# HGRN2 tile products in seven visits a group, each level raised whole by GpSimd

## The edit

The 24 steps are no longer spread over twelve slots. Each level's three blocks go one after the other in one burst, levels 0 and 1 in the same, so that there are seven bursts. `BURSTS` gives their places in k-steps of the projection (8 a unit): 16, 29, 42, 55, 68, 80 and 92, so that some stand inside a unit, between two k-steps of its sum. GpSimd raises a whole level by two operations over all 1152 tokens, where it took six, and starts when the third block's product is done. `ka` gets a third buffer, in the space of `hs_f`, so that the keys of all blocks of a level can be held at once. The places of ScalarE's key copies, of the merges on VectorE and of the block copies are given by tables. The matmuls themselves are the same.

```diff
-def level(i):
-
-    return i // NB, i % NB
-
-
-def steps_in(slot):
-    return [i for i in (2 * slot, 2 * slot + 1) if 0 <= i < NSTEP]
+BURSTS = {16: (0, 1), 29: (2,), 42: (3,), 55: (4,), 68: (5,), 80: (6,), 92: (7,)}
+KA_EARLY = {1: [(1, 0), (1, 1), (1, 2)], 3: [(2, 0), (2, 1), (2, 2)], 5: [(3, 1), (3, 2)],
+            6: [(4, 0), (4, 1), (4, 2)], 8: [(5, 0), (5, 1), (5, 2)]}
+KA_LATE = {4: [(3, 0)]}
+MERGES = {2: (0, 1), 4: (2,), 5: (3,), 7: (4,), 9: (5,)}
+KEEPS = {10: [(6, 2)], 12: [(7, 1), (7, 2)]}
...
         ka = [sb("ka", [P, BW], F32, hgrn_scope), ktok[3]]
         hs_f = sb("hs_f", [P, NC - 1, P], F32, hgrn_scope)
+        ka.append(hs_f[:, 3:6, :].rearrange("p c n -> p (c n)"))
...
-    up_ready = Count(sem("up_ready"), LEVELS * NB)
+    up_ready = Count(sem("up_ready"), LEVELS)
...
-            def project(g, t, b, hb, cols_n=P):
+            def project(g, t, b, hb, cols_n=P, between=None):
...
                 for k in range(KT):
+                    if between is not None and k > 0:
+                        levels_at(g, KT * between + k)
...
+            def levels_at(g, at):
+
+                for lv in BURSTS.get(at, ()):
+                    for b in range(NB):
+                        level_step(g, lv, b)
+
+            def level_step(g, lv, b):
+                i = step(lv, b)
+                if lv == 0:
+                    pe.wait_ge(q_ready, g * 3 + 1)
+                elif lv <= IN_BLOCK:
+                    pe.wait_ge(ka_ready.sem, ka_ready.at(g, i - NB + 1))
+                else:
+                    pe.wait_ge(up_ready.sem, up_ready.at(g, lv - 1))
+                if b == 0:
+                    if lv == 1 or lv == 4:
+                        pe.wait_ge(ms_read, g * NB + (2 if lv == 1 else 3))
+                    elif lv == 3 or lv == 5:
+                        pe.wait_ge(v_kept, g * NB + (2 if lv == 3 else 3))
+                    elif lv > IN_BLOCK:
+                        pe.wait_ge(lv_merged.sem, lv_merged.at(g, 1 if lv == 6 else 5))
+                for j in range(CB):
+                    c = b * CB + j
+                    s = 1 << (lv - 1) if lv else 0
+                    w = max(BS, s)
+                    for t in range(P // w):
+                        rows = slice(w * t, w * (t + 1))
+                        out = lv_out(lv, b)[rows, j * w:(j + 1) * w]
+                        own = slice(c * P + w * t, c * P + w * (t + 1))
+                        other = slice(c * P + w * (t ^ 1), c * P + w * ((t ^ 1) + 1))
+                        if lv == 0:
+                            last = pe.matmul(out, k_sum[:, own], q_t[:, own], start=True, stop=True)
+                        elif lv <= IN_BLOCK:
+                            last = pe.matmul(out.rearrange("p (n two s) -> p n two s", two=2, s=s),
+                                             ka[b][:, j * P + w * t:j * P + w * (t + 1)],
+                                             pairs(1, 2, s, c * P + w * t, w), start=True, stop=True)
+                        else:
+                            last = pe.matmul(out, (kf_t, kb_t)[t % 2][:, own], (qf_t, qb_t)[t % 2][:, other],
+                                             start=True, stop=True)
+                last.then_inc(lv_ready.sem, 1)
...
             def hgrn(g, k):
-                for i in steps_in(k):
...
-                    last.then_inc(lv_ready.sem, 1)
+                levels_at(g, KT * (k + 1))
                 for i in turns_in(k):
                     kind, b = TURNS[i]
                     if i == 0:
-                        pe.wait_ge(up_ready.sem, up_ready.at(g, LEVELS * NB))
+                        pe.wait_ge(up_ready.sem, up_ready.at(g, LEVELS))
...
-                    project(g, 6 + k // NB, k % NB, b_tile(k)[1])
+                    project(g, 6 + k // NB, k % NB, b_tile(k)[1], between=k)
...
+            def gather_keys(g, lv, b):
+
+                if lv == 1:
+                    act.wait_ge(q_ready, g * 3 + 3)
+                else:
+                    wait(up_ready, g, lv - 1)
+                s = 1 << (lv - 1)
+                act.activation(ka[b][:, :].rearrange("p (n two s) -> p n two s", two=2, s=s),
+                               pairs(0, 3, s, b * BW, BW), ACT.Copy).then_inc(ka_ready.sem, 1)
+
+            def hgrn_late(g, k):
+                for lv, b in KA_LATE.get(k, ()):
+                    gather_keys(g, lv, b)
...
-                    wait(lv_ready, g, i - 1)
-                    s = 1 << (lv - 1)
-                    act.activation(ka[i % 2][:, :].rearrange("p (n two s) -> p n two s", two=2, s=s),
-                                   pairs(0, 3, s, b * BW, BW), ACT.Copy).then_inc(ka_ready.sem, 1)
-                for i in steps_in(k - 1):
-                    lv, b = level(i)
-                    if lv <= IN_BLOCK or (lv, b) in ((6, 0), (6, 1), (7, 0)):
-                        continue
-                    wait(lv_ready, g, i + 1)
+                for lv, b in KA_EARLY.get(k, ()):
+                    gather_keys(g, lv, b)
+                for lv, b in KEEPS.get(k, ()):
+                    wait(lv_ready, g, step(lv, b) + 1)
...
+                    hgrn_late(g, k)
                     if k == 12:
                         load_states(g)
                     b_evac(g, k)
...
+                for lv in MERGES.get(k, ()):
+                    wait(lv_ready, g, step(lv, NB - 1) + 1)
...
-                if k in JOINS and k <= 4:
+                if k in JOINS and k <= 5:
...
-            def hgrn(g, k):
-                for i in steps_in(k):
-                    lv, b = level(i)
-                    if lv == 0:
-                        continue
+            def hgrn(g):
+                for lv in range(1, LEVELS + 1):
                     s = 1 << (lv - 1)
-                    n = BW // (2 * s)
-                    wait(lv_ready, g, i + 1)
+                    n = T // (2 * s)
+                    wait(lv_ready, g, step(lv, NB - 1) + 1)
                     if lv == 1:
                         pool.wait_ge(q_ready, g * 3 + 3)
-                    if lv == 2 and b == 0:
-                        wait(decay_ok, g, 1)
-                    if lv in (3, 4, 6) and b == 0:
-                        wait(decay_ok, g, {3: 2, 4: 3, 6: 4}[lv])
-                    if lv > 1:
-                        wait(up_ready, g, i - 2 * NB + 1)
+                    else:
+                        wait(up_ready, g, lv - 1)
+                    if lv in (2, 3, 4, 6):
+                        wait(decay_ok, g, {2: 1, 3: 2, 4: 3, 6: 4}[lv])
                     for upper in (0, 1):
-                        v = kq[:, 2 * upper:2 * upper + 2, blk(b)].rearrange(
+                        v = kq[:, 2 * upper:2 * upper + 2, :].rearrange(
                             "p a (n two s) -> p a n two s", two=2, s=s)[:, :, :, upper, :]
-                        other = b * BW // s + 1 - upper
-                        w = decays[lv - 1][:, :, other:other + 2 * n - 1:2].rearrange("p a (n s) -> p a n s", s=1)
+                        w = decays[lv - 1][:, :, 1 - upper::2].rearrange("p a (n s) -> p a n s", s=1)
                         ins = pool.tensor_tensor(v, v, w.broadcast_to([P, 2, n, s]), ALU.mult)
                     ins.then_inc(up_ready.sem, 1)
```

More of the change, by code:

```diff
@@ L700, in mixers, with step @@
     hrstd_ok, o_final, o_stored, soh_stored = sem("hrstd_ok"), sem("o_final"), sem("o_stored"), sem("soh_stored")
+    def step(lv, b):
+        return lv * NB + b
     def parts_at(k):
@@ L1150, in _ @@
             for k in range(8 * NB):
-                project(g, 6 + k // NB, k % NB, k % NB)
+                project(g, 6 + k // NB, k % NB, k % NB, between=k)
                 if k == 0:
@@ L1308, in hgrn @@
                                       ).then_inc(hs_loaded, 16)
-                for i in steps_in(k):
-                    lv, b = level(i)
-                    if lv == 0 or lv > IN_BLOCK:
-                        continue
-                    if lv == 1:
-                        act.wait_ge(q_ready, g * 3 + 3)
-                    else:
-                        wait(up_ready, g, i - 2 * NB + 1)
-                    wait(lv_ready, g, i - 1)
-                    s = 1 << (lv - 1)
-                    act.activation(ka[i % 2][:, :].rearrange("p (n two s) -> p n two s", two=2, s=s),
-                                   pairs(0, 3, s, b * BW, BW), ACT.Copy).then_inc(ka_ready.sem, 1)
-                for i in steps_in(k - 1):
-                    lv, b = level(i)
-                    if lv <= IN_BLOCK or (lv, b) in ((6, 0), (6, 1), (7, 0)):
-                        continue
-                    wait(lv_ready, g, i + 1)
+                for lv, b in KA_EARLY.get(k, ()):
+                    gather_keys(g, lv, b)
+                for lv, b in KEEPS.get(k, ()):
+                    wait(lv_ready, g, step(lv, b) + 1)
                     w = 1 << (lv - 1)
@@ L1689, in join_decays @@
                 if k == 4:
-                    wait(up_ready, g, NB)
+                    wait(up_ready, g, 1)
```

(8 more changed lines are left out.)

## What the kernel has to compute

```python
q = jax.nn.silu(hq)
log_f = jnp.logaddexp(jnp.log(lb3), jnp.log1p(-lb3) + jax.nn.log_sigmoid(u))
k = -jnp.expm1(log_f)
# inside a chunk, for every pair of tokens i >= j:
decay = jnp.exp(b[i] - b[j])            # b = cumsum of log_f
attn = jnp.einsum("bcihk,bcijhk,bcjhk->bcijh", qc, decay, kc)
o_intra = jnp.einsum("bcijh,bcjhv->bcihv", attn, vc)
```

## Where the time went without the edit

| | |
|---|---|
| median of three runs | 3015.77 us |
| profiled execution | 3016.74 us (span 3015.0 us) |
| TensorE (PE) busy | 2976.6 us, 99% |
| TensorE weight loads (PEld) busy | 2828.8 us, 94% |
| VectorE (DVE) busy | 1751.1 us, 58% |
| ScalarE (ACT) busy | 1351.2 us, 45% |
| GpSimd (POOL) busy | 942.8 us, 31% |
| GpSimd, the raises (L2033) | 291.2 + 59.3 us, 336 operations |
| GpSimd idle before the raises, released by TensorE L1025 and L1029 | 130.5 + 30.8 us and 5.4 us |
| granted TensorE clock, mean | 0.998 |

### Profiler output for the unedited kernel

How to read it: one execution, slowest core, us unless ns; L and a number is a source line. 1 busy time by engine, 2 the same in 40 slices (tenths; PEclk the granted TensorE clock), 3 DMA queues, 4 the chain that set the end, 5 groups by cost and what they waited for, 6 DMA issues and landing times. The chain is left out here.

```text
span 3015.0 us, 57464 instructions
## 1 busy us (share of the span) xinstructions
PE 2976.6 (99%) x22229; PEld 2828.8 (94%) x22229; DVE 1751.1 (58%) x3002; ACT 1351.2 (45%) x2650; POOL 942.8 (31%) x1086
## 2 busy tenths in 40 slices
PE   6999999999999999999999999999999999999999
PEld 5899999999999999999999999999999999998887
DVE  4746857668568476685784633344368445455554
ACT  6445456455554554555645542212243222224443
POOL 0024435246245353462353520000113343340110
PEclk9999999999999999999999999999999999999999
DMA  7723122122122221221222325442311322227653
GB/s 259 266 65 102 52 78 80 49 78 82 45 91 71 61 96 49 79 78 49 73 82 65 121 91 155 137 127 84 125 39 53 87 65 75 77 65 247 201 182 104
DMA packets 294016, 300.29 MB, mean 100 GB/s; under 512 B 13240, under 2 KB 254768, under 8 KB 293808
## 3 DMA queue, kind: packets, MB, share of 16 engines
q1 hardware_dynamic: 247968, 230.17, 24.6%
q10 hardware_dynamic: 45840, 67.27, 7.1%
HBM read 247.93 MB, written 49.46 MB: 99 GB/s over the span
## 5 line engine op out<-in xcount | busy, mean ns | idle before, releaser
L889 PE MATMUL bank<-h_hi,w_hi 128*128 128x384 f32 x2496 | 863.7, 346 | 0.0
L889 PE MATMUL bank<-h_hi,w_lo 128*128 128x384 f32 x2496 | 836.0, 335 | 0.0
L889 PE MATMUL bank<-h_lo,w_hi 128*128 128x384 f32 x2496 | 835.2, 335 | 0.0
L889 PEld LDWEIGHTS bank<-h_hi,w_hi 128*128 128x128 f32 x2496 | 469.0, 188 | 12.7 <-issue 7.3
L889 PEld LDWEIGHTS bank<-h_lo,w_hi 128*128 128x128 f32 x2496 | 469.4, 188 | 0.6
L889 PEld LDWEIGHTS bank<-h_hi,w_lo 128*128 128x128 f32 x2496 | 468.6, 188 | 0.0
L2033 POOL TENSOR_TENSOR kq<-kq,fg 128x384 f32<-128x384 f32 x288 | 291.2, 1041 | 161.3 <-PE bank L1025 130.5
L1562 DVE SCALAR_TENSOR_TENSOR acc<-bank,taps,acc 128x372 f32<-128x372 f32 (+5 forms) x512 | 249.1, 507 | 68.0 <-ACT acc L1189 56.6
L1277 ACT ACTIVATE cumb<-cumb,tok_g 128x128 f32<-128x128 f32 x576 | 176.0, 389 | 72.7 <-POOL cumb L1994 72.7
L2439 PE MATMUL bank<-a_hi,v_hi 128*128 128x384 f32 x480 | 160.9, 335 | 2.7 <-DVEq L3227 1.9
L1530 DVE TENSOR_TENSOR w_lo<-raw,w_hi 128x1024 fp32r<-128x1024 f32 x104 | 140.3, 1349 | 38.3 <-ACT w_hi L1170 38.3
(11 more groups left out here) (389 smaller groups left out, 6897.2 us busy)
## 6 DMA issues: line engine op xcount, KB each, us to landing
raw<-in_w_in SPq DMA_DIRECT2D x104, 512.0 KB, 4.1
raw<-in_ffn_w SPq DMA_DIRECT2D x78, 512.0 KB, 5.7
cumb<-cum_scratch SPq DMA_DIRECT2D x72, 512.0 KB, 6.1
ada_late<-in_ada_w SPq DMA_DIRECT2D x8, 2048.0 KB, 9.4
raw_d<-in_ffn_w SPq DMA_DIRECT2D x32, 512.0 KB, 5.4
small<-gate_scratch ACTq DMA_DIRECT2D x72, 192.0 KB, 2.4
hid_scratch<-small SPq DMA_DIRECT2D x20, 576.0 KB, 3.6
s_sum<-hid_scratch ACTq DMA_DIRECT2D x53, 192.0 KB, 3.7
```

Source lines behind the costliest of these rows:

```text
L889: last = pe.matmul(out, w[i][:, k, :], h[:, k, blk(hb)], start=(k == 0 and j == 0), stop=(k == KT - 1 and j == 2))
```

## Expected

The prediction took TensorE, busy 99% of the span, to bound the kernel. From 3015.8 us it took 12 us for fewer visits and added 7 us of stalls, giving 3011 us, range 2999 to 3027.

## Measured

Slower: a run takes 1.3% more time than it did.

The changed kernel takes 3053.07 us (median of four runs, 3051.12 to 3058.11), the kernel before 3015.14 us in the same comparison: ratio 1.0129, interval 1.0116 to 1.0141. It is slower by 38 us.

A forecast was written before the change was run, and what follows sets the result against it.

The forecast's parts named there:

- What the seven visits save: TensorE's visits from the projections to the levels: twelve a group become seven, four to five fewer at 0.35 us, 12 us in all.
- That only TensorE's time moves the end: Whole stage: TensorE is busy 99% of the span, so only what takes or gives its time changes the total.
- its wait for the keys: TensorE between bursts: after level 1 the chain needs near 8.3 us, the last block is wanted after 7.3: about 1 us stall.
- all stalls of a group: TensorE waiting for keys across all levels of one group: 0.9 us a group, 7 us in all.
- The length of the raise of level 1: GpSimd's two large operations at level 1: perhaps 6.2 to 6.8 us, from four small operations in 4.64 us.
- the sum: Forecast total: 3015.8 us, less 12 for fewer visits, plus 7 for stalls, gives 3011 us.
- the chain from product to keys: Between two bursts: GpSimd raises the whole level, ScalarE copies keys, TensorE multiplies; near 8.3 us after level 1.
- The way to the other side: Large GpSimd operations save nothing per element; levels 1, 2, 3 each stall TensorE over 1 us: 24 us, 3028 us; slower 0.28.

## Looking back

### Why the prediction was wrong

The main cause: GpSimd's raises (its multiplications of queries and keys by a level's decays) and VectorE's operations with two SBUF inputs hold each other up, one whole instruction at a time, and the change made the raise's instructions 2.5 times as long (912 to 2251 ns, median) and put them where VectorE's result was wanted at once. VectorE then freed the projection's PSUM banks late, TensorE idled, and its clock fell behind the longest idle time. With the raises cut to a few columns and everything else as in the changed kernel, TensorE had no wait in seven of the eight groups (0.15 us in the last) and the time was 3005.0 us, 48 us less than the changed kernel's 3053.1 us and below the 3015.6 us of the kernel before. With only four more, and shorter, operations at each of levels 5 and 6 it was 3030.6 us, 22 us less.

Step by step:

- **What the seven visits save: right.** I took 12 us, from 0.35 us of entering and leaving a visit. The kernel with hardly any raises shows what the bursts bring by themselves, since TensorE had no wait in this stretch before the change either: 3005.0 against 3015.6 us, 10.7 us.
- **That only TensorE's time moves the end, and that the price would be its wait for the keys: half right.** The wait after level 1 was there, in the place named. It cost 1.8 us a group, not the 0.9 us that I took for all stalls of a group: 1.23 us until the first keys, then steps 0.46 us apart instead of 0.21. The later levels had no such wait in the first seven groups, level 3 neither, though I had thought it possible.
- **The length of the raise of level 1, 6.2 to 6.8 us: too short.** It took 7.46 us. I scaled the time of four small operations and did not ask what VectorE would do meanwhile. A joining of decays (the VectorE operation that forms the next level's decays) with two SBUF inputs, 1.34 us alone, started in the first of the two raise operations, lasted 3.11 us, and the second raise operation took its turn after it. With that joining one slot later the raise took 6.34 us, within what I had taken, the waits for the keys fell from 9.9 to 1.9 us in all, and the time was 3042.1 us, 11 us less; a part of that is the clock, which then fell in three groups and not in seven.
- **The step that failed: the sum had no term for VectorE.** I counted GpSimd's operations only as a link of the chain from product to keys. Seven groups have three waits each for the convolution, the VectorE work that frees a projection's PSUM bank, 0.51, 0.66 and 2.20 us; with matmuls that restart after each, that is 3.8 us a group (0.68 + 0.72 + 2.36), and behind the last one TensorE ran at 1.2 GHz for some 3 us, another 1.5 us. 3.8 + 1.5 + 1.8 = 7.1 us is what the stretch that holds the levels takes more in such a group than with hardly any raises, 65.9 against 58.8 us. The trace of before had the sign: the operation that finishes a block of the convolution (`b_t`, `c_t`) takes 0.55 us when free; its median was 1.2 us for these two tiles, most of whose blocks ran beside raises, and at most it took 1.38 us, longer by 0.83 us, the length of one small raise operation at its least. In the changed kernel `c_t` started 0.1 us into a raise operation and ended 0.4 us after it (2.48 us), while the same operation with one of its inputs in PSUM (`z_t`) took 0.56 us in the middle of a raise operation, and the convolution, with one input in PSUM too, kept its 2.53 us. The Trainium skill has the rule in "SBUF — State Buffer", sections "Who interferes with whom" and "Summary: rules for kernel authors": a VectorE instruction with two SBUF inputs contends with a GpSimd instruction that reads SBUF, and the one that issues second fully blocks. The traces agree: `c_t` came second and waited, and where the joining had started before the second raise operation of level 1, it was GpSimd that waited (4.30 us for that operation).
- **The way to the other side: not the one that happened.** I had named large operations that save nothing per element, with waits at levels 1, 2 and 3, 3028 us. In fact they saved: a level's raise from level 4 on took 4.2 to 4.8 us, against 5.1 to 5.5 us as six operations. The time was lost by their length as single instructions.

Length is not all of it. With six short operations at every level, started and signalled as in the changed kernel, the time was 3038.3 us: TensorE's waits for the convolution fell from 23.6 to 4.1 us in all, but the raise of level 1 took 8.00 us, the waits for the keys of level 2 rose from 9.9 to 14.2 us, and the clock fell behind them in half of the groups. With the same bursts but raises in small operations, started and signalled block by block, it took 3023.3 us, still 8 us above the one before: the stretch is 2.6 us longer than with hardly any raises, of which about 1.3 us go with the wait for the last keys of level 2, where the six small operations of level 1 had taken 8.39 us, and the rest with two waits for the convolution.

With the first joining later and six operations at levels 5 and 6 the kernel took 3019.8 us. Waits of 0.5, 0.3 and 0.2 us are left, about 1.9 us with the restarts and the spread of the three steps; less the 1.4 us that the visits save, they leave the stretch 0.6 us longer than before (60.7 against 60.1 us). The 0.5 us come from one more collision of the same kind: the joining of 128x288, 0.45 us when free, took 2.60 us beside the long raise of level 3, which these last two edits leave long; with six short operations at every level TensorE did not wait at that place. That an order of the work exists which keeps all 10.7 us is not shown.

### What to carry to other kernels

Before merging GpSimd operations into fewer and longer ones, list VectorE's operations with two SBUF inputs that run beside them, and what waits for those: here a collision cost up to one whole instruction of the other engine, so the longest instruction, not the busy time, bounds its price. An operation whose duration comes in two clusters in the trace of before (0.55 and 1.2 us here) may already collide; the timeline shows whether the long ones are those beside the other engine. Where TensorE never waits, look also for how much slack the engines have that free its banks: here a wait of 2.2 us cost 3.9 us with the restart and the lower clock behind it.

### What the runs showed that I had not expected

- The clock did not fall after every wait of the same length. After the wait of 2.2 us it fell in all seven groups of the changed kernel, but in only three of seven groups with the joining later, which has the same three waits for the convolution; after some 1.2 us for the keys it fell in three of eight groups of the kernel with six operations at levels 5 and 6. A fall cost about 1.5 us where groups with and without it can be compared. The Trainium skill, "TensorE: Matmul & The Clock Gate", section "What's actually happening", says that the window in which the chip judges activity is free-running; that the fall depends on more than the length of the wait agrees with it, and what it depends on here was not tried.
- One and the same VectorE operation, the joining of 128x1152, took 1.34 us beside an idle GpSimd, 2.1 us where a raise operation had 0.9 us still to run, and 3.11 us where it had 1.9 us to run.
- GpSimd lengthens by the same meeting: the raise of level 1 took 7.46 us with the joining in its middle and 6.34 us with the joining at its end.
